# Split loads of the key and value caches, expert rows gathered in quarters and turned on VectorE, empty slots skipped by the gather

### What is the reference?

```python
h  = modulate(rms_norm(x), shift, scale)            # adaLN
q_lat, kv_lat, k_pe, q_s, k_s, v_s = split(h @ w_in)
# group A, sample streams: the cache holds 512 keys of a 256-wide latent and a 32-wide rotary part
s  = einsum('bqhc,bkc->bhqk', q_abs, lat) + einsum('bqhr,bkr->bhqk', q_pe, kpe)
o_lat = einsum('bhqk,bkc->bqhc', softmax(s), lat)   # the same latent rows are keys and values
# group B: sliding window attention; both groups -> w_out -> x
h  = modulate(rms_norm(x), ...)                     # 384 rows of 1024
gate, top = top_4_of_32(h @ w_router + b_router)
y[tok] += gate * (clamped_swiglu(h[tok] @ w_gate_up[e]) @ w_down[e])
```

### What does the change do?

There are two parts. (1) The cache loads of a stream are split. `load_keys(b)` (latT, krT) waits only until `score` of stream b - 2 is done and has a semaphore of its own. `load_values(b)` (lat) still waits for `weigh` of stream b - 2, and PE waits for it only at `weigh` of stream b. (2) ACT copies each row of h into four quarters and stores 1536 rows of 256 to `h_rows`. The gather runs three times a block, once for 32 slots, with 128 indices for rows of 256 (quarter p of a slot lands on partition 32p + slot). The indices of empty slots lie beyond the gather's bound, so that it skips them. One DVE transpose in 32x32 squares makes `xT` out of `x_slots`; PE's and ACT's work on `x_slots` is gone.

```diff
-            if b >= 2:
-                pool.wait_ge(S["pv_done"], SAMPLE_AT[b - 2] + 1)
+        def load_keys(b):
+            k = b % 2
+            if b >= 2:
+                pool.wait_ge(S["scored"], SAMPLE_AT[b - 2] + 1)
...
+        def load_values(b):
+            if b >= 2:
+                pool.wait_ge(S["pv_done"], SAMPLE_AT[b - 2] + 1)
+            nc.gpsimd.dma_start(lat[:, b % 2], cache_lat[b]).then_inc(value_sem[b % 2], 16)
+        load_keys(0)
+        load_keys(1)
+        load_values(0)
+        load_values(1)
+        for b in range(2, NB_DEC):
+            load_keys(b)
+            if b > 2:
+                load_values(b - 1)
...
+        load_values(NB_DEC - 1)
...
+        nc.gpsimd.memset(x_slots[:, :, :], 0.0).then_inc(S["slots_zeroed"], 1)
...
-                pool.wait_ge(S["xT_filled"], i * 2)
+                pool.wait_ge(S["xT_ready"], i)
...
+            for g in range(NSUB):
+                nc.gpsimd.indirect_dma_start(
+                    out=x_slots[:, g, :], out_offset=None, in_=h_rows,
+                    in_offset=bass.IndirectOffsetOnAxis(ap=cur_idx[:, g:g + 1], axis=0),
+                    bounds_check=4 * NT * P - 1, oob_is_err=False).then_inc(S["gathered"], 16)
...
-            nc.scalar.dma_start(h_rows[t * P:(t + 1) * P, :], h[:, t, :]).then_inc(S["h_stored"], 16)
+            for p in range(4):
+                nc.scalar.copy(h_parts[:, t, p, :, :], h[:, t, :].rearrange("n (k p c) -> n p k c", k=KT, p=4)[:, p])
...
-            turned("xT_filled", i * 2 + 3, xT, 0, 1, "xT_ready")
-            turned("xT_filled", i * 2 + 4, xT, 1, 1, "xT_ready")
...
-        nc.vector.tensor_copy(slot_tok[:, :], bank("table")[0:CAP, 0:NBLK]).then_inc(S["v_emptied"], 1)
+        nc.vector.tensor_scalar(empty_slot[:, :], bank("table")[0:CAP, 0:NBLK], 0.0, FAR, ALU.is_equal, ALU.mult)
+        step(nc.vector.tensor_tensor(empty_slot[:, :], empty_slot[:, :], bank("table")[0:CAP, 0:NBLK], ALU.add))
+        for p in range(4):
+            for g in range(NSUB):
+                last = nc.vector.tensor_scalar(slot_tok[p * SUB:(p + 1) * SUB, g, :], empty_slot[g * SUB:(g + 1) * SUB, :],
+                                               float(p * NT * P - 1), None, ALU.add)
...
+        def turn_x(i):
+            v.wait_ge(S["gathered"], i * (16 * NSUB) + 16 * NSUB)
+            nc.vector.transpose(xT[:, :, :, :].rearrange("p g k c -> p (g k c)"),
+                                x_slots[:, :, :].rearrange("p g c -> p (g c)")).then_inc(S["xT_ready"], 1)
...
             swiglu(i, 1)
+            v.wait_ge(S["unit_used"], moe_used(i, 7))
+            turn_x(i + 1)
...
-                pe.wait_ge(cache_sem[k], 16 * 4 * (n // 2 + 1))
+                pe.wait_ge(key_sem[k], 16 * 3 * (n // 2 + 1))
...
+                pe.wait_ge(value_sem[n % 2], 16 * (n // 2 + 1))
...
-            pe.wait_ge(S["gathered"], i * 16 + 32)
-            turn_x(0, 1)
-            products(i, 9, ps[:, 4, :], ps[:, 5, :], aT, False, False)
+            products(i, 9, ps[:, 4, :], ps[:, 5, :], a_of, False, False)
             turn_act(1)
-            pe.wait_ge(S["xT_ready"], i * 2 + 3)
-            turn_x(1, 1)
```

More of the change, by code:

```diff
@@ L63 @@
 SUB = 32
+NSUB = 3
+FAR = 1.0e6
+ROW = D // 4
 MAIN = 64
@@ L278, in build @@
     bias_p2 = sb("bias_p2", [NE, 3 * D], BF16, late)
+    h_parts = sb("h_parts", [P, NT, 4, KT, SUB], F32, late)
     late.close()
@@ L292, in build @@
     chosen = sb("chosen", [P, NT, NE], BF16, tab)
+    empty_slot = sb("empty_slot", [CAP, NBLK], F32, tab)
     tab_end = nc.sbuf_base
@@ L295, in build @@
     moe = ExitStack()
-    x_slots = sb("x_slots", [CAP, D], F32, moe)
-    xT = sb("xT", [P, KT, CAP], F32, moe)
+    x_slots = sb("x_slots", [P, NSUB, ROW], F32, moe)
+    xT = sb("xT", [P, NSUB, KT, SUB], F32, moe)
     aT = sb("aT", [P, KT, CAP], F32, moe)
@@ L328, in build @@
     got_sem = [sem(f"got_rows{n}") for n in range(NT * TOPK)]
-    cache_sem = [sem(f"cache_full{s}") for s in range(2)]
+    key_sem = [sem(f"keys_full{s}") for s in range(2)]
+    value_sem = [sem(f"values_full{s}") for s in range(2)]
     early, late_jobs = psum_jobs()
@@ L531, in _ @@
         emptied(pool, "ckT", NT - 1)
[L532 removed]
+        def load_keys(b):
+            k = b % 2
             if b >= 2:
[L534 to L535 removed]
+                pool.wait_ge(S["scored"], SAMPLE_AT[b - 2] + 1)
             own = slice(SEQ + own_tokens(b).start, SEQ + own_tokens(b).stop)
             for dst, src in ((latT[:, k, :, 0:PAST], cache_lat_t[b]), (krT[NOPE:QK, k], cache_kr_t[b][:, 0:HALF_S]),
[L538 to L539 removed]
+                             (krT[QK:P, k, 0:PAST - HALF_S], cache_kr_t[b][:, HALF_S:PAST])):
+                nc.gpsimd.dma_start(dst, src).then_inc(key_sem[k], 16)
             nc.gpsimd.tensor_copy(latT[:, k, :, PAST:KEYS_S], ckT[:, :, own]).then_inc(S["own_ready"], 1)
@@ L573, in gather @@
             if not first:
-                pool.wait_ge(S["gathered"], i * 16)
-                pool.wait_ge(S["xT_filled"], i * 2)
-            col = slot_tok[:, 0:1] if first else slot_tok[:, bass.ds(i, 1)]
+                pool.wait_ge(S["gathered"], i * (16 * NSUB))
+                pool.wait_ge(S["xT_ready"], i)
+            col = slot_tok[:, :, 0] if first else slot_tok[:, :, bass.ds(i, 1)].rearrange("p g n -> p (g n)")
             nc.gpsimd.tensor_copy(cur_idx[:, :], col).then_inc(S["idx_ready"], 1)
@@ L600, in _ @@
         pool.wait_ge(S["out_stored"], 16 * n_out)
-        pool.wait_ge(S["gathered"], (n_ovf + NE + 1) * 16)
+        pool.wait_ge(S["gathered"], (n_ovf + NE + 1) * (16 * NSUB))
     @block.scalar
@@ L805, in _ @@
         for t in range(NT):
-            nc.scalar.dma_start(h_rows[t * P:(t + 1) * P, :], h[:, t, :]).then_inc(S["h_stored"], 16)
+            for p in range(4):
+                nc.scalar.copy(h_parts[:, t, p, :, :], h[:, t, :].rearrange("n (k p c) -> n p k c", k=KT, p=4)[:, p]).then_inc(
+                    S["h_parted"], 1)
+        for t in range(NT):
+            a.wait_ge(S["h_parted"], 4 * (t + 1))
+            nc.scalar.dma_start(h_rows.rearrange("(p n) c -> n p c", p=4)[t * P:(t + 1) * P],
+                                h_parts[:, t, :, :, :].rearrange("n p k c -> n p (k c)")).then_inc(S["h_stored"], 16)
         for t in range(NT):
@@ L1187, in _ @@
         filled(v, "table")
-        nc.vector.tensor_copy(slot_tok[:, :], bank("table")[0:CAP, 0:NBLK]).then_inc(S["v_emptied"], 1)
+        nc.vector.tensor_scalar(empty_slot[:, :], bank("table")[0:CAP, 0:NBLK], 0.0, FAR, ALU.is_equal, ALU.mult).then_inc(
+            S["v_emptied"], 1)
+        v.wait_ge(S["v_emptied"], ordinal[("table",)])
+        step(nc.vector.tensor_tensor(empty_slot[:, :], empty_slot[:, :], bank("table")[0:CAP, 0:NBLK], ALU.add))
[3 more added lines that the diff above has]
+                                               float(p * NT * P - 1), None, ALU.add)
+        last.then_inc(S["slots_ready"], 1)
         v.wait_ge(S["gates_exped"], NT)
@@ L1602, in _ @@
         pe.wait_ge(S["bias_ready"], 1)
[L1603 to L1609, removed]
-        turn_x(0, 1)
-        pe.wait_ge(S["xT_ready"], 1)
-        turn_x(1, 1)
         def bias(main, extra, cols):
@@ L1639, in products, with x_of, a_of @@
                     q = 2 * k + c
-                    ins = nc.tensor.matmul(extra[q * SUB:(q + 1) * SUB, :], srcT[:, kt0 + k, MAIN:CAP], w[:, k, c, :],
+                    ins = nc.tensor.matmul(extra[q * SUB:(q + 1) * SUB, :], srcT(kt0 + k, 2), w[:, k, c, :],
                                            start=(first and k == 1), stop=last)
             ins.then_inc(S["unit_used"], 1)
+        def x_of(kt, g):
+            return xT[:, g, kt, :]
+        def a_of(kt, g):
+            return aT[:, kt, g * SUB:(g + 1) * SUB]
         def expert_block(i):
@@ L1657, in expert_block @@
                 for j in range(4):
-                    if f == 0 and j % 2 == 0:
-                        pe.wait_ge(S["xT_ready"], i * 2 + j // 2 + 1)
-                    products(i, 4 * f + j, ps[:, f, :], ps[:, 2 + f, :], xT, j == 0, j == 3)
+                    if f == 0 and j == 0:
+                        pe.wait_ge(S["xT_ready"], i + 1)
+                    products(i, 4 * f + j, ps[:, f, :], ps[:, 2 + f, :], x_of, j == 0, j == 3)
                     if (f, j) == (1, 1):
```

30 lines of the change are left out of this document (13 added, 17 removed).

### Where does the old version spend its time?

How to read it: one execution, slowest core, us unless ns; L and a number is a source line. 1 busy time by engine, 2 the same in 40 slices (tenths; PEclk the granted TensorE clock), 3 DMA queues, 4 the chain that set the end, 5 groups by cost and what they waited for, 6 DMA issues and landing times.

```text
span 1563.4 us, 29314 instructions
## 1 busy us (share of the span) xinstructions
PE 1406.1 (90%) x11986; PEld 671.2 (43%) x11986; DVE 484.7 (31%) x942; ACT 382.7 (24%) x733; POOL 129.3 (8%) x198
## 2 busy tenths in 40 slices
PE   1799778796699999999999999999999999999990
PEld 0596445585343444443434444334434443344330
DVE  0312433364323222232332222323322223232225
ACT  1113332302122222222222222222222222222222
POOL 2205011060000000000000000000000000000003
PEclk8798888797799999999999999999999999999995
DMA  8764253412499999999999999999999999999955
GB/s 307 261 233 160 86 215 150 156 65 108 164 374 389 379 377 371 401 391 381 393 382 385 383 377 397 380 393 387 389 377 380 380 396 379 398 391 376 389 232 207
DMA packets 79277, 497.94 MB, mean 318 GB/s; under 512 B 10661, under 2 KB 11957, under 8 KB 26145
## 3 DMA queue, kind: packets, MB, share of 16 engines
q1 hardware_dynamic: 60336, 437.98, 71.6%
q0 software_dynamic: 11664, 38.77, 8.0%
q10 hardware_dynamic: 7248, 20.82, 3.5%
HBM read 475.20 MB, written 23.25 MB: 319 GB/s over the span
## 4 chain that ended last, share of the span: by engine, by line
PE 87%; DMA 4%; DVE 4%; ACT 2%; issue 2%; POOL 0%; SPq 0%; DVEq 0%; ACTq 0%; POOLq 0%
PE ps L1635 44%; PE ps L1640 21%; PE ps L1322 4%; PE ps L1350 4%; PE ps L1561 3%; DMA ring<-in_ada_w 2%; PE ps L1304 2%; PE ps L1447 1%; PE ps L1620 1%; ACT aT L821 1%; PE ps L1518 1%; DMA lat<-in_cache_lat 1%; PE ps L1622 1%; PE ps L1390 1%; DVE y_got L1255 1%
## 5 line engine op out<-in xcount | busy, mean ns | idle before, releaser
L1635 PE MATMUL ps<-ring,xT 128*32 128x512 f32 x4096 | 537.9, 594 | 0.0
L1640 PE MATMUL ps<-ring,xT 128*32 128x512 f32 x2048 | 315.3, 592 | 0.0
L1635 PEld LDWEIGHTS ps<-ring,xT 128*32 128x32 f32 x4096 | 188.5, 110 | 215.8 <-issue 113.1
L1635 PE MATMUL ps<-ring,aT 128*32 128x512 f32 x2048 | 250.8, 595 | 7.6 <-ACT aT L821 7.6
L1207 DVE TENSOR_SCALAR glu<-ps 64x512 f32<-64x512 f32 x64 | 43.7, 683 | 499.5 <-PE ps L1640 499.5
L1640 PEld LDWEIGHTS ps<-ring,xT 128*32 128x32 f32 x2048 | 100.2, 110 | 125.3 <-issue 74.8
L1640 PE MATMUL ps<-ring,aT 128*32 128x512 f32 x1024 | 139.3, 592 | 0.0
L829 ACT COPY half_a<-ps 64x512 f32<-64x512 f32 x64 | 37.3, 582 | 366.2 <-PE ps L1640 366.2
L1635 PEld LDWEIGHTS ps<-ring,aT 128*32 128x32 f32 x2048 | 69.7, 109 | 112.1 <-issue 76.6
L1238 DVE TENSOR_TENSOR y_blk<-ps,half_y 32x512 f32<-32x512 f32 x32 | 21.8, 682 | 270.1 <-ACT half_y L845 270.1
L577 POOL COPY cur_idx<-slot_tok 96x1 int32 (+1 forms) x33 | 5.9, 180 | 1075.2 <-PE ps L1322 1017.8
(11 more groups left out here) (267 smaller groups left out, 1306.5 us busy)
## 6 DMA issues: line engine op xcount, KB each, us to landing
ring<-in_moe_w SPq DMA_DIRECT2D x384, 1024.0 KB, 7.6
ring<-in_ada_w SPq DMA_DIRECT2D x24, 1024.0 KB, 9.8
y_rows<-y_blk ACTq DMA_DIRECT2D x32, 384.0 KB, 7.0
ring<-in_in_w SPq DMA_DIRECT2D x6, 960.0 KB, 10.5
y_rows<-qabs POOLq DMA_DIRECT2D x15, 384.0 KB, 12.1
latT<-in_cache_lat_t POOLq DMA_DIRECT2D x8, 512.0 KB, 3.7
lat<-in_cache_lat POOLq DMA_DIRECT2D x8, 512.0 KB, 6.1
ring<-in_out_w SPq DMA_DIRECT2D x4, 1024.0 KB, 10.0
```

The lines of the kernel that those rows point to most:

```text
L1635: nc.tensor.matmul(main[q * SUB:(q + 1) * SUB, :], srcT[:, kt0 + k, g * SUB:(g + 1) * SUB], w[:, k, c, :], start=False, stop=(last and k = ...
L1640: ins = nc.tensor.matmul(extra[q * SUB:(q + 1) * SUB, :], srcT[:, kt0 + k, MAIN:CAP], w[:, k, c, :], start=(first and k == 1), stop=last)
```

### What were the times without the change?

| | |
|---|---|
| median of 3 runs | 1561.32 us (1559.69 to 1564.57) |
| the profiled execution | 1565.28 us, its span 1563.4 us |
| PE busy | 1406.1 us, 90% of the span |
| DVE, ACT, POOL busy | 484.7, 382.7, 129.3 us |
| attention | about 160 to 316 us from the start |
| expert loop | about 409 to 1522 us, 32 blocks |
| HBM read, written | 475.20 MB, 23.25 MB |

### What happened to the run time?

Faster: a run takes 3.2% less time than it did.

The changed kernel takes 1510.96 us (median of 4 runs, 1506.77 to 1519.23) against 1561.53 us, a ratio of 0.9681 with a 95% interval of 0.9635 to 0.9727: faster. The forecast was 1510. Its profiled execution took 1513.1 us, where the sum of steps had given 1513.6.

What follows compares the result with a forecast made beforehand. PE was taken to bound the expert loop, DMA close behind, and cache waits to stall attention. Attention -30.6, blocks -24.6, start +3.5 sum to -51.7: 1565.3 to 1513.6 profiled, forecast median 1510, range 1495 to 1534.

Steps and rivals of the forecast that it cites:

- The waits of attention: Attention on PE: six cache gaps ahead of stream scores go, 27.4 us; ring waits give back 3.5 and 1.4.
- The clock: Attention: slow scores and other matmuls behind gaps return to full clock, 12.1 us, counted as 10.1 without stream 6.
- 2.0 for a slow stretch behind that new gap: Attention, pass 6: the new wait for the ring lowers the clock behind it and costs 2.0 us.
- my 30.6: Attention in all: 27.4 + 10.1 - 3.5 - 2.0 - 1.4 = 30.6 us less.
- The block: Expert block on PE: removing the first x_slots transpose round saves 0.77 us, 24.6 over 32 blocks; the second saves nothing.
- DVE's transpose: Expert block on DVE: the 128 x 768 transpose takes 1.0 us and is covered by 7.9 us, so costs nothing.
- I expect them to fall: Expert loop: DMA losses of a block fall, since 96 reads become 192 shorter ones and none are repeated.
- The 3.2 us a block that I called lost: Expert loop: 3.2 us of DMA time a block go into the gather and the y store.
- Rival B: Expert loop: DMA takes over as bound, blocks stay at 34.7 us, -27.1 us in all, 1534; chance 0.14.
- The start: Start of the expert loop: index steps, two more gathers and a cold clock make it 3.5 us longer, between +1 and +6.
- C: Rival: attention gives most back to the ring, streams 2 and 4 gain nothing, -38.8 us in all, 1522; chance 0.14.
- E: Rival: pass 6 and clock give nothing back, -39.5 us in attention, start +1, 1498; chance inside the forecast's 0.64.

Runs made afterwards that it cites:

- ring_shift: Changed kernel with mod_part passes moved so the ring units of passes 6 and 17 get one pass more between request and use; 1494.51 us, ratio 0.9578.
- cache_only: Kernel before with only part 1, the split cache loads with earlier key requests; 1526.60 us, ratio 0.9771.
- no_skip: Changed kernel with empty slots' indices again those of token 0, so no slot is skipped; 1509.31 us, ratio 0.9686.
- turns_between: Changed kernel with four unneeded 96 x 96 PE transposes put between units 8 and 9 of each block; 1528.10 us, ratio 0.9820.
- turns_in_bubble: Changed kernel with four unneeded 96 x 96 PE transposes put behind those of lin, in PE's wait for aT; 1508.83 us, ratio 0.9699.
- lin_earlier: Changed kernel with half of the glu and sig product left out for f = 1, so lin is ready earlier; 1512.38 us, ratio 0.9706.
- bias_in_bubble: Changed kernel with the next block's gate and up biases moved behind the transposes of lin, in PE's wait for aT; 1492.11 us, ratio 0.9560.
- five_gathers: Changed kernel with two of the three gathers of each block made again into an unread buffer; 1515.33 us, ratio 0.9724.
- joint_wait: Kernel before with cache loads issued in the new order, but PE waits for keys and values together at the scores; 1537.47 us, ratio 0.9833.

### Why was the prediction right?

**The waits of attention.** All six gaps went, as forecast (27.4 us), and the ring took 3.52 us in pass 6 (3.5 forecast) and 3.34 in pass 16 (3.67). Pass 11 met no wait. Net 22.8 us against 22.5.

**The clock.** This was counted too low on one side and was lucky on the other. ring_shift, which has neither waits nor slow scores, gives the zero line of 107.0 us. Before, attention stood 47.4 us above it: 27.4 for the gaps, 2.3 for the ring, so 17.7 for the clock, where I had counted 12.1. In the profiled execution after, it stood 17.0 above: 6.9 of waits and 10.1 of clock. What is left over by subtraction here is also seen directly: PE's busy time in attention, for 730 or 731 matmuls each, is 120.8 us before, 113.4 after and 103.3 in ring_shift, 17.6 and 10.1 us apart from the last, at granted clocks of 0.82, 0.89 and 0.98. The net of 7.6 us is close to my 8.1 (10.1 less 2.0), but from larger parts. The step "2.0 for a slow stretch behind that new gap" is the one that was mis-sized: from stream 2's scores to stream 3's there are 21.58 us, 12.18 in ring_shift, so with 3.52 of waiting 5.9 go to the clock. In cache_only the same stretch is 16.52 us, with 2.81 of waiting 1.5 to the clock. Seven profiles of kernels with the new loads and the old passes have attention at 117.8 to 118.5 us (cache_only, no_skip, turns_between, turns_in_bubble, lin_earlier, bias_in_bubble, five_gathers); only that of the changed kernel has 124.05. In most profiled executions the gain of the cache loads is thus 36 us, and my 30.6 was that of an unfavourable one: that it came out to 0.2 us is luck.

**The block.** The step was right in kind, and turns_between and turns_in_bubble show both of its halves: the round between two units is the gain, the one in the bubble is worth nothing. The size was off, 0.62 for 0.77 us, 19.8 for 24.6 in all, for the reason given under lin_earlier.

**DVE's transpose.** 0.97 us (1.0 forecast), done at 406.36 with the next block's products at 412.7: free. The Trainium skill (VectorE: DVE Perf Modes, The three transpose paths) had led to an estimate of 1.9 us; the trace has half of that.

**DMA.** It did not become the bound, but "I expect them to fall" and "a DMA share under 1" were wrong: the share is 0.98 to 1.00 in all kernels, and no_skip, with nothing skipped, moves its 13.37 MB in 34.06 us without one wait of PE for a transfer. The share says that some transfer is under way, not that there is no room. The 3.2 us a block that I called lost were slack. Rival B is out at this block length and at 33.39 too; where DMA does bind was not found. The Trainium skill (DMA: Bandwidth & Descriptors, Where 436 GB/s comes from) puts a core's HBM traffic at some 358 GB/s; these kernels hold 381 to 395 over 335 us. As a bound for this kernel the figure did not apply: the same page (Bandwidth, Measured) gives some 358 as each core's part when both cores of a pair stream, and here one core runs.

**The start.** +2.0 for +3.5. Two terms were larger: the twelve index steps took 2.74 us for 1.8, and the gathers stand 1.33 to 1.42 apart rather than 1.00. Two things made more than up for it. The last gather lands 376.19 - 374.04 = 2.15 us behind its issue, where the single large one had taken 406.87 - 402.33 = 4.54, a term that I had left out. And the 1.3 us for a cold clock, for which no row had given a price, were not there: the first 16 products took 3.45 us, before 3.54.

**Sum.** Against the forecast the block lost 4.8 us and the start gave 1.5, and the early stage of the profiled execution happened to be 4 us shorter. The nearness of 1513.6 and 1513.1 is therefore partly chance. So is that of the medians, 1510 and 1510.96: they would agree if some executions gain 6 us more in attention, against the 4.8 lost in the blocks, but only one execution of each kernel was profiled, so this is not shown.

**The rivals' prices.** C and E count the 2.0 us of stream 6 that the forecast had left out, and E leaves out the 1.4 at pass 16. On the forecast's own terms C comes to 1524 and E, the lower edge, to 1502. The measured time lies inside either way.

### What carries over to other kernels?

When a wait goes, follow the queue that fed the next one: here the time moved to the ring, and one pass more between its request and its use was worth another 16 us. A DMA share of 1.00 is no bound until something waits for DMA; test it by adding traffic, as no_skip and five_gathers do. Work that stood in a bubble gives nothing when it is removed, but the bubble can take other work, here the biases. And price a piece of work between two pipelined groups over both groups, not from start to start.

### What did the runs show of the hardware?

- A gap of 2.7 to 3.5 us on PE in pass 6 was followed by a half clock that was over by the next `mod_part`, seven us later (1.06 us in cache_only), or that still held ten us later (1.94 us in the changed kernel and in joint_wait). The length of the gap does not decide between the two (3.51 us in lin_earlier, 3.52 in the changed kernel); what does was not settled.
- Two more gathers of 128 indices a block (five_gathers) cost 1.01 us of POOL each, with 0.30 us between them. The block stayed at 34.06 us; ahead of the first block they cost 3.0 us.
- A DMA share of 0.99 to 1.00 went with 381 GB/s (turns_between), 387 (lin_earlier) and 395 GB/s (bias_in_bubble).
